# The last tile's gates stored in two halves: 64 tokens by SyncE, 64 by ScalarE in column chunks

## The chip, the core and the metric

The kernel runs on one core of one Trainium2 chip. The metric is the time of one execution on the device in microseconds, as the median of several runs. The core has TensorE (PE), VectorE (DVE), ScalarE (ACT), GpSimd (POOL) and SyncE (SP), each with its own instruction queue, and 16 DMA engines that all queues share. SyncE's and ScalarE's DMA instructions go through two DMA queues of their own, named q1 and q10 in the profile.

## The reference

One step of a hybrid encoder layer over 1024 prompt frames and 64 frames of a running stream: chunked band attention and retention, and then PEER, a retrieval over 128 x 128 single-neuron experts. Only PEER bears on the change:

```python
best_s, best_pos = lax.top_k(cand_s, P_TOPK)          # 16 experts for each of 8 heads
expert = jnp.take_along_axis(cand_i, best_pos, axis=-1)
gate = jax.nn.softmax(best_s, axis=-1)
a = jnp.einsum('td,thkd->thk', hb, expert_u[expert]).astype(jnp.float32)
act = (jax.nn.gelu(a, approximate=False) * gate).astype(hb.dtype)
return jnp.einsum('thk,thkd->td', act, expert_v[expert])
```

An expert's number is i * 128 + j. Every token has 128 pairs (expert, gate).

## The kernel before

The program is a row of stages: `project`, `mix`, `route`, `spread` and `experts`. Each stage gives each engine an instruction list of its own; a stage ends (`Stage.__exit__`) with a barrier of all engines, which an engine reaches when it has issued its last instruction. A DMA that is still under way doesn't hold the barrier, its issue does.

The first 448 tokens take their experts by rows, with gathers from DRAM (GpSimd fetches, VectorE multiplies), beside the dense work. The other 640 tokens (5 tiles of 128, `NTD`) are done densely: for each j from 0 to 127, all 128 experts (i, j) are applied to all 640 tokens, and the result is multiplied by a gate that is zero almost everywhere. These gates stand in DRAM as `gates[j][i][t]`, 128 x 128 x 640 numbers of 4 bytes, 42 MB.

`spread` makes them. For 8 tokens at a time (a step), VectorE makes two one-hot tables, ScalarE copies one of them to `rows`, TensorE multiplies them token by token into PSUM, and ScalarE copies the result into a tile `g[slot]` of [i, j, 128 tokens] (L1623), which adds 1 to `g_out`. A tile has 16 steps. There are two such tiles in SBUF: `g[0]` (spr_g in the trace) and `g[1]` (pass_g, as it is part of the memory that is handed over to `experts`). A full tile goes out by SyncE in one store of 8 MB (L1542); the last tile, the fifth, lies in `g[0]` and goes out by ScalarE behind its last copy, in four stores of 16, 16, 32 and 64 rows j (`CHUNKS`, L1634 to L1636), each with a semaphore of its own, `g_last[0..3]`. In a store, one (i, j) gives one run of 128 tokens, 512 bytes, so a store of n rows is 128 x n runs.

SyncE, when tiles 3 and 4 are stored (L1548, L1549), uses the free memory of `g[1]` for loads of the next stage: u of j = 0, 1 (2 x 512 KB), v of j = 0, 1 (2 x 512 KB), the accumulator's start `acc` (2560 KB), and the picks and their gates for the first 448 tokens (`load_picks`, three DMAs each, some 200 KB).

`experts` starts behind the barrier. TensorE multiplies u of a j with the tokens (`up`), ScalarE applies gelu, VectorE multiplies by the gates that SyncE has loaded (`load_g`, L1722; L1919), and the products go through v into `acc`. ScalarE rounds u and v (L1820, L1825) and GpSimd forms the remainders (L1760, L1765). What waits for the last tile's gates: SyncE's first gate load for `g_last[0]` (L1729) and its load of `own` for all four (L1738), ScalarE's first v for `g_last[0]` and `[1]`, GpSimd's fifth fetch for all four (L1789), since v, `own` and half of the ring of rows lie where `g[0]` lay. SyncE's u loads of j = 2, 3 wait for GpSimd (L1713).

Of the kernel before, what the change touches and what calls it, by code (L numbers as in the profile page):

```python
# [17 lines left out]
P = 128  # L18
# [29 lines left out]
NTD = TD // P  # L48
# [4 lines left out]
def at(start, size):  # L53

    return slice(start, start + size) if isinstance(start, int) else bass.ds(start, size)
# [1422 lines left out]
def block_of_u(d, j):  # L1478

    return d["u"][at(j, 1), :, :].rearrange("o p n -> p (o n)")  # L1480
# [7 lines left out]
def load_picks(eng, out, src, sem):  # L1488

    eng.dma_start(out[:, 0:N0].rearrange("p (t s) -> p t s", s=SLOTS),  # L1490
                  src[0:NS, :, :].rearrange("t p s -> p t s")).then_inc(sem, 16)
    for c in range(2):
        eng.dma_start(out[HS * c:HS * c + HS, N0:CHOSEN], src[NS, 0:HS, HS * c:HS * c + HS]).then_inc(sem, 16)


def spread(nc, d, o):

    B = 8
    BANKS = 4
    with Stage(nc, "spr") as s:  # L1500
        rt = s.sb("rt", [P, 3, NTD * P])
        place = s.sb("place", [P, 2, NTD * P], BF16)
        iota = s.sb("iota", [P, P])
        iotas = s.sb("iotas", [P, P, B], BF16)
        hot_i = s.sb("hot_i", [P, 2, P, B], BF16)
        places_j = s.sb("places_j", [P, B, P], BF16)
        hot_j = s.sb("hot_j", [P, 2, B, P], BF16)
        rows = s.sb("rows", [P, 2, B, P])
        cols = s.sb("cols", [P, 2, B, P])
        o.g0_base = nc.sbuf_base  # L1510
        g = s.sb("g0", [P, PK, P]), o.g1
        gp = s.pb("gp", [P, BANKS, B * P])
        rt_in, iota_set, tables = s.sem("rt_in"), s.sem("iota_set"), s.sem("tables")
        hot_i_ready, hot_j_ready = s.sem("hot_i_ready"), s.sem("hot_j_ready")
        rows_ready, cols_ready = s.sem("rows_ready"), s.sem("cols_ready")
        spread_ready, g_out = s.sem("spread_ready"), s.sem("g_out")
        g_stored = [s.sem("g_stored0"), s.sem("g_stored1")]

        FREE = 2
        block = s.block()  # L1520

        def tiles(eng, body):

            with eng.Fori(0, NTD // 2) as pair:
                body(2 * pair, 0, pair, P)
                body(2 * pair + 1, 1, pair, P)
            body(NTD - 1, 0, NTD // 2, P)

        def steps(t, n):

            return enumerate([t * (P // B) + q for q in range(n // B)])

        @block.sync
        def _(sp):
            sp.dma_start(rt[:, :, :], d["route"]).then_inc(rt_in, 16)
            sp.sem_inc(g_stored[0], 16)
            sp.sem_inc(g_stored[1], 16)

            def body(t, slot, pair, n):

                sp.wait_ge(g_out, t * (P // B) + n // B + BANKS)
                sp.dma_start(d["gates"].rearrange("j i t -> i j t")[:, :, at(t * P, n)],  # L1542
                             g[slot][:, :, 0:n]).then_inc(g_stored[slot], 16)

            with sp.Fori(0, NTD // 2) as pair:
                body(2 * pair, 0, pair, P)
                body(2 * pair + 1, 1, pair, P)
            sp.wait_ge(g_stored[0], 16 * (NTD // 2) + 16)  # L1548
            sp.wait_ge(g_stored[1], 16 * (NTD // 2) + 16)  # L1549
            for j in range(2):  # L1550
                sp.dma_start(o.u_raw[:, j, :], block_of_u(d, j)).then_inc(o.u_in[j], 16)
            for j in range(2):
                sp.dma_start(o.v_raw[:, j, :], block_of_v(d, j)).then_inc(o.v_in[j], 16)
            sp.dma_start(o.acc[:, :, :], d["x2"][S0:TOK, :].rearrange("(t p) e -> p t e", p=P)).then_inc(o.acc_in, 16)
            load_picks(sp, o.eid, d["eid"], o.eid_in)
            load_picks(sp, o.gate, d["gate"], o.gate_in)

        @block.gpsimd
        def _(pool):
            nc.gpsimd.iota(iota[:, :], [[1, P]], base=0, channel_multiplier=0,  # L1560
                           allow_small_or_imprecise_dtypes=True).then_inc(iota_set, 1)

        @block.vector
        def _(dve):
            dve.wait_ge(iota_set, 1)
            nc.vector.tensor_copy(iotas[:, :, :], iota[:, :].rearrange("p (k o) -> p k o", o=1).broadcast_to([P, P, B])
                                  ).then_inc(tables, 1)
            nc.vector.tensor_copy(places_j[:, :, :], iota[:, :].rearrange("p (o k) -> p o k", o=1).broadcast_to([P, B, P])
                                  ).then_inc(tables, 1)
            dve.wait_ge(rt_in, 16)  # L1570
            nc.vector.tensor_copy(place[:, :, :], rt[:, 0:2, :]).then_inc(tables, 1)
            dve.wait_ge(tables, 3)

            def body(t, slot, pair, n):
                for q, step in steps(t, n):
                    tok = t * P + q * B
                    nc.vector.tensor_tensor(hot_j[:, q % 2, :, :], places_j[:, :, :],
                                            place[:, 1, at(tok, B)].rearrange("p (b o) -> p b o", o=1).broadcast_to([P, B, P]),
                                            ALU.is_equal).then_inc(hot_j_ready, 1)
                    dve.wait_ge(rows_ready, step + 1)  # L1580
                    nc.vector.tensor_tensor(hot_i[:, q % 2, :, :], iotas[:, :, :],
                                            place[:, 0, at(tok, B)].rearrange("p (o b) -> p o b", o=1).broadcast_to([P, P, B]),
                                            ALU.is_equal).then_inc(hot_i_ready, 1)
                    dve.wait_ge(hot_j_ready, step + 1)
                    dve.wait_ge(spread_ready, step + 1)
                    nc.vector.tensor_tensor(cols[:, q % 2, :, :], hot_j[:, q % 2, :, :],
                                            rt[:, 2, at(tok, B)].rearrange("p (b o) -> p b o", o=1).broadcast_to([P, B, P]),
                                            ALU.mult).then_inc(cols_ready, 1)

            tiles(dve, body)  # L1590

        @block.tensor
        def _(pe):
            pe.sem_inc(spread_ready, FREE)

            def body(t, slot, pair, n):
                for q, step in steps(t, n):
                    pe.wait_ge(rows_ready, step + 1 + FREE)
                    pe.wait_ge(cols_ready, step + 1)
                    pe.wait_ge(g_out, step + 1)  # L1600
                    for b in range(B):
                        last = nc.tensor.matmul(gp[:, q % BANKS, b * P:(b + 1) * P], rows[:, q % 2, b, :], cols[:, q % 2, b, :],
                                                start=True, stop=True)
                    last.then_inc(spread_ready, 1)

            tiles(pe, body)

        @block.scalar
        def _(act):
            act.sem_inc(rows_ready, FREE)  # L1610
            act.sem_inc(g_out, BANKS)

            def body(t, slot, pair, n):

                act.wait_ge(g_stored[slot], 16 * pair + 16)
                def copy_rows(q, step):
                    act.wait_ge(hot_i_ready, step + 1)
                    act.wait_ge(spread_ready, step + 1)
                    nc.scalar.copy(rows[:, q % 2, :, :], hot_i[:, q % 2, :, :].rearrange("p k b -> p b k")).then_inc(rows_ready, 1)

                def gates_out(q, step):
                    act.wait_ge(spread_ready, step + 1 + FREE)
                    nc.scalar.copy(g[slot][:, :, at(q * B, B)],  # L1623
                                   gp[:, q % BANKS, :].rearrange("p (t j) -> p j t", t=B)).then_inc(g_out, 1)

                for q, step in steps(t, n):
                    copy_rows(q, step)
                    if q:
                        gates_out(q - 1, step - 1)
                gates_out(q, step)  # L1630

            tiles(act, body)
            act.wait_ge(g_out, NTD * (P // B) + BANKS)
            for (lo, hi), sem in zip(CHUNKS, o.g_last):  # L1634
                act.dma_start(d["gates"].rearrange("j i t -> i j t")[:, lo:hi, (NTD - 1) * P:NTD * P],
                              g[0][:, lo:hi, :]).then_inc(sem, 16)  # L1636


def experts(nc, d, h2, o):
# [491 lines left out]
```

## Time and profile before

| what | us |
|---|---|
| median of 3 runs | 3650.61 |
| lowest, highest | 3646.82, 3652.65 |
| the profiled execution | 3646.82 |
| its span in the trace | 3645.1 |
| `spread` runs from about | 1471 to 1735 |
| `experts` runs from about | 1736 to 3645 |
| TensorE, VectorE, ScalarE, GpSimd busy | 3326.1, 2508.0, 1083.5, 1763.8 |

The span is what the trace holds; 1.7 us of the execution's time lie around it. Times within the rows count from the start of the span. Busy time doesn't hold the instructions that issue a DMA; they stand in the timeline under names such as ACTq and SPq. The length of such a row is the time that its queue spent on the issue, and "us to landing" is counted from the start of the issue to the last byte's arrival.

### The profile page before, as it was taken

What the parts mean: (1) busy time and instruction counts of PE and PEld (TensorE: products, weight loads), DVE (VectorE), ACT (ScalarE), POOL (GpSimd) and SP (SyncE); (2) the same over time, 40 slices, a digit from 0 to 9 for tenths busy, and PEclk for the clock granted to TensorE, in tenths of its full rate; (3) what the DMA queues carried; (4) which work ended last, traced back from release to release, by engine and by line L of the source; (5) the groups of instructions that cost most, each with busy time, mean ns of one, the idle gap of its engine ahead of it and who ended that gap; (6) DMA issues with size and microseconds to landing.
All of it is one profiled execution on the core that took longest, in us unless ns stands there. A gap on an engine that the chain in (4) does not pass through costs nothing.

```text
span 3645.1 us, 51611 instructions
## 1 busy us (share of the span) xinstructions
PE 3326.1 (91%) x18470; PEld 2845.6 (78%) x18470; DVE 2508.0 (69%) x5406; ACT 1083.5 (30%) x1690; POOL 1763.8 (48%) x1339
## 2 busy tenths in 40 slices
PE   8999996999988995566899999999999999999998
PEld 6888884566657995565898888888888888888887
DVE  3111104443334999898488888889888899899998
ACT  3121112334321221798222222222222222222221
POOL 0000005232300554000577887878877777777785
PEclk9999997999999997899899999999999999999999
DMA  4222215222141000257899999999999899999997
GB/s 171 98 98 93 94 63 195 106 91 94 67 165 42 21 19 13 75 167 224 284 335 337 360 355 355 359 357 356 364 347 348 323 353 342 346 354 351 354 359 290
DMA packets 338483, 831.48 MB, mean 228 GB/s; under 512 B 25904, under 2 KB 132784, under 8 KB 336048
## 3 DMA queue, kind: packets, MB, share of 16 engines
q0 software_dynamic: 129024, 469.82, 34.8%
q1 hardware_dynamic: 165456, 314.88, 24.7%
q10 hardware_dynamic: 43872, 45.29, 3.6%
q8 instruction: 51, 0.84, 0.1%
q14 instruction: 80, 0.66, 0.1%
HBM read 741.09 MB, written 88.80 MB: 228 GB/s over the span
## 4 chain that ended last, share of the span: by engine, by line
PE 30%; DVE 17%; issue 4%; POOL 1%; another core or an unknown queue 1%; DVEq 0%; ACT 0%
PE exp_vp L2033 15%; PE exp_up L2016 14%; DVE exp_now L1962 10%; DVE pass_g L1933 3%; DVE pass_g L1955 1%; DVE exp_up L1919 1%; DVE exp_ring L1955 1%; DVE exp_am_lo L1924 1%; POOL exp_u_lo L1760 0%; POOL exp_v_lo L1765 0%; POOL exp_ring L1774 0%; DVE exp_now L1958 0%; POOL pass_g L1774 0%; DVEq L1961 0%
## 5 line engine op out<-in xcount | busy, mean ns | idle before, releaser
L2016 PE MATMUL exp_up<-dense_h_hi,exp_u_hi 128*128 128x320 f32 x2048 | 653.3, 319 | 85.9 <-DVE exp_am_lo L1924 54.9
L2016 PE MATMUL exp_up<-dense_h_lo,exp_u_hi 128*128 128x320 f32 x2048 | 636.6, 311 | 0.0
L2016 PE MATMUL exp_up<-dense_h_hi,exp_u_lo 128*128 128x320 f32 x2048 | 634.7, 310 | 0.0
L1933 DVE TENSOR_TENSOR pass_g<-pass_g,exp_vp 128x512 f32<-128x512 f32 x640 | 436.4, 682 | 199.0 <-PE exp_vp L2033 159.9
L2033 PE MATMUL exp_vp<-exp_v_hi,exp_am_hi 128*128 128x512 f32 x1280 | 505.8, 395 | 0.1
L2033 PE MATMUL exp_vp<-exp_v_hi,exp_am_lo 128*128 128x512 f32 x1280 | 505.1, 395 | 0.0
L2033 PE MATMUL exp_vp<-exp_v_lo,exp_am_hi 128*128 128x512 f32 x1280 | 504.1, 394 | 0.0
L2016 PEld LDWEIGHTS exp_up<-dense_h_hi,exp_u_hi 128*128 128x128 f32 x2048 | 388.7, 190 | 137.9 <-DVE exp_am_lo L1924 75.6
L1760 POOL TENSOR_TENSOR exp_u_lo<-pass_g,exp_u_hi 128x1024 fp32r<-128x1024 f32 x128 | 308.3, 2410 | 273.7 <-ACT exp_u_hi L1820 269.0
L2016 PEld LDWEIGHTS exp_up<-dense_h_lo,exp_u_hi 128*128 128x128 f32 x2048 | 388.0, 189 | 24.9
L2016 PEld LDWEIGHTS exp_up<-dense_h_hi,exp_u_lo 128*128 128x128 f32 x2048 | 388.2, 190 | 0.0
L1829 ACT ACTIVATE exp_up<-exp_up 128x320 f32<-128x320 f32 x256 | 108.0, 422 | 715.3 <-PE exp_up L2016 578.4
L1765 POOL TENSOR_TENSOR exp_v_lo<-pass_g,exp_v_hi 128x1024 fp32r<-128x1024 f32 x128 | 308.8, 2412 | 22.7 <-ACT exp_v_hi L1825 20.2
L1834 ACT CAST exp_am_hi<-exp_up 128x320 fp32r<-128x320 f32 x256 | 109.3, 427 | 684.9 <-DVE exp_up L1919 512.7
L340 PE MATMUL prj_zp<-prj_w_hi,prj_hT_hi 128*128 128x512 f32 x792 | 308.8, 390 | 0.0
L340 PE MATMUL prj_zp<-prj_w_lo,prj_hT_hi 128*128 128x512 f32 x792 | 308.1, 389 | 0.0
L1962 DVE SCALAR_TENSOR_TENSOR exp_now<-exp_ring,pass_g,exp_now 128x1024 f32<-128x1024 f32 x224 | 287.7, 1285 | 8.4
L1962 DVE SCALAR_TENSOR_TENSOR exp_now<-pass_g,exp_now 128x1024 f32<-128x1024 f32 x220 | 282.6, 1285 | 9.7 <-DVE exp_now L1962 0.9
L2033 PEld LDWEIGHTS exp_vp<-exp_v_lo,exp_am_hi 128*128 128x128 f32 x1280 | 242.0, 189 | 55.5
L340 PE MATMUL prj_zp<-prj_w_hi,prj_hT_lo 128*128 128x512 f32 x704 | 273.9, 389 | 0.0
L1420 PE MATMUL rt_qp<-rt_h2T,mid_late 128*128 128x128 f32 x2304 | 260.9, 276 | 9.2 <-DMA rt_h2T<-scratch_h2T 9.2
L1955 DVE CUSTOM_DVE_ANT_0 exp_ring<-exp_now,exp_ring 128x1024 f32<-128x1024 f32 x224 | 268.0, 1219 | 0.3 <-issue 0.2
(214 smaller groups left out, 6089.3 us busy)
## 6 DMA issues: line engine op xcount, KB each, us to landing
pass_g<-in_u SPq DMA_DIRECT2D x128, 512.0 KB
pass_g<-in_v SPq DMA_DIRECT2D x128, 512.0 KB
pass_g<-scratch_gates SPq DMA_DIRECT2D x128, 320.0 KB
scratch_z<-prj_zo ACTq DMA_DIRECT2D x33, 768.0 KB, 3.5
prj_w_raw<-in_w_in SPq DMA_DIRECT2D x44, 512.0 KB, 4.6
scratch_gates<-spr_g SPq DMA_DIRECT2D x2, 8192.0 KB, 30.5
scratch_gates<-pass_g SPq DMA_DIRECT2D x2, 8192.0 KB, 30.5
mix_zg<-scratch_z SPq DMA_DIRECT2D x9, 1024.0 KB
```

Source lines behind the costliest of these rows:

```text
L340: last = nc.tensor.matmul(zp[:, bank(i), :], hT[p][:, k, i * P:(i + 1) * P], (w_hi, w_lo)[q][:, slot, k, :], start=(k == 0 and n == 0), st ...
L1420: last = nc.tensor.matmul(qp[:, hc % 3, 0:P], wq[:, k, hc * PK:(hc + 1) * PK], h2T[:, t % 2, k, :], start=(k == 0), stop=(k == KD - 1))
L1760: nc.gpsimd.tensor_tensor(u[1][:, j % 2, :], u_raw[:, j % 2, :], u[0][:, j % 2, :].bitcast(F32), ALU.subtract).then_inc(u_lo_ready, 1)
L1765: nc.gpsimd.tensor_tensor(v[j // 2 % 2][1][:, j % 2, :], v_raw[:, j % 2, :], v[j // 2 % 2][0][:, j % 2, :].bitcast(F32), ALU.subtract).the ...
L1829: nc.scalar.activation(up[:, g, 0:GW], up[:, g, 0:GW], ACT.Gelu).then_inc(gelu_ready, 1)
L1834: nc.scalar.copy(am[0][:, half, o, cols(g)], up[:, g, 0:GW]).then_inc(am_hi_ready, 1)
L1919: V.tensor_tensor(up[:, g, 0:GW], up[:, g, 0:GW], gt[:, j % 2, cols(g)], ALU.mult).then_inc(prod_ready, 1)
L1933: V.tensor_tensor(acc[:, t, c], acc[:, t, c], vp[:, n % 4, :], ALU.add).then_inc(added, 1)
L1955: V.tensor_tensor_reduce(out=row(n), in0=now[:, :], in1=row(n), scale=1.0, scalar=0.0, op0=ALU.mult, op1=ALU.add, accum_out=dot[:, c:c + 1 ...
L1962: V.scalar_tensor_tensor(out=now[:, :], in0=row(n), scalar=dot[:, c:c + 1], in1=now[:, :], op0=ALU.mult, op1=ALU.add).then_inc(taken, 1)
L2016: last = nc.tensor.matmul(up[:, g, 0:GW], u[a][:, o, k * P:(k + 1) * P], h2[b][:, k, cols(g)], start=(k == 0 and n == 0), stop=(k == KD - ...
L2033: last = nc.tensor.matmul(vp[:, bank, :], am[b][:, 1 - half, o, t * P:t * P + P], v[1 - half][a][:, o, c], start=(o == 0 and n == 0), stop ...
```

## The change

The store of the last tile is cut in two by tokens. Its first 64 tokens, which the first 8 of its 16 steps make, are stored by SyncE in one DMA of all 128 rows j. This stands in SyncE's list behind the two u loads and ahead of the v loads, behind a wait for the eighth copy (`g_out` at 4 + 72). A new semaphore `g_half` takes its completion, and SyncE waits for it as its last instruction of the stage. ScalarE's four stores behind the last step are the same in number and rows, with only the last 64 tokens in them. A run of one (i, j) is now 64 tokens, 256 bytes, in all five stores. Nothing is changed in `experts`.

```diff
--- before.py
+++ after.py
@@ -1516,7 +1516,10 @@
         spread_ready, g_out = s.sem("spread_ready"), s.sem("g_out")
         g_stored = [s.sem("g_stored0"), s.sem("g_stored1")]
 
+        g_half = s.sem("g_half")
+
         FREE = 2
+        HALF = P // 2
         block = s.block()
 
         def tiles(eng, body):
@@ -1549,11 +1552,15 @@
             sp.wait_ge(g_stored[1], 16 * (NTD // 2) + 16)
             for j in range(2):
                 sp.dma_start(o.u_raw[:, j, :], block_of_u(d, j)).then_inc(o.u_in[j], 16)
+            sp.wait_ge(g_out, (NTD * P - HALF) // B + BANKS)
+            sp.dma_start(d["gates"].rearrange("j i t -> i j t")[:, :, (NTD - 1) * P:NTD * P - HALF],
+                         g[0][:, :, 0:HALF]).then_inc(g_half, 16)
             for j in range(2):
                 sp.dma_start(o.v_raw[:, j, :], block_of_v(d, j)).then_inc(o.v_in[j], 16)
             sp.dma_start(o.acc[:, :, :], d["x2"][S0:TOK, :].rearrange("(t p) e -> p t e", p=P)).then_inc(o.acc_in, 16)
             load_picks(sp, o.eid, d["eid"], o.eid_in)
             load_picks(sp, o.gate, d["gate"], o.gate_in)
+            sp.wait_ge(g_half, 16)
 
         @block.gpsimd
         def _(pool):
@@ -1632,8 +1639,8 @@
             tiles(act, body)
             act.wait_ge(g_out, NTD * (P // B) + BANKS)
             for (lo, hi), sem in zip(CHUNKS, o.g_last):
-                act.dma_start(d["gates"].rearrange("j i t -> i j t")[:, lo:hi, (NTD - 1) * P:NTD * P],
-                              g[0][:, lo:hi, :]).then_inc(sem, 16)
+                act.dma_start(d["gates"].rearrange("j i t -> i j t")[:, lo:hi, NTD * P - HALF:NTD * P],
+                              g[0][:, lo:hi, HALF:P]).then_inc(sem, 16)
 
 
 def experts(nc, d, h2, o):
```

## Rows read from the trace of the kernel before

**Rows 1.** The page: the span, and the chain that ended last, by line.

```profile
span 3645.1 us, 51611 instructions
...
PE exp_vp L2033 15%; PE exp_up L2016 14%; DVE exp_now L1962 10%; DVE pass_g L1933 3%; DVE pass_g L1955 1%; DVE exp_up L1919 1%; DVE exp_ring L1955 1%; DVE exp_am_lo L1924 1%; POOL exp_u_lo L1760 0%; POOL exp_v_lo L1765 0%; POOL exp_ring L1774 0%; DVE exp_now L1958 0%; POOL pass_g L1774 0%; DVEq L1961 0%
```

**Rows 2.** Stretches: length, busy PE, PEld, DVE, ACT, POOL, clock, DMA share, GB/s.

```profile
1722.00:1736.00 14.00, 0.00 (x0) 0.00 (x0) 0.00 (x0) 0.17 (x1) 0.00 (x0) 0.60 0.97 274
1736.00:1756.00 20.00, 16.65 (x96) 16.65 (x96) 2.98 (x6) 8.30 (x12) 7.74 (x4) 0.77 1.05 322
1765.00:1800.00 35.00, 35.00 (x196) 31.88 (x196) 16.30 (x29) 8.57 (x14) 17.34 (x14) 0.99 0.64 233
```

**Rows 3.** ScalarE's timeline, last tile: start, length, line, what [idle before].

```profile
1698.22 1.07 ACT L1623 COPY spr_g<-spr_gp 128x1024 f32<-128x1024 f32 x1
...
1720.56 1.01 ACT L1623 COPY spr_g<-spr_gp 128x1024 f32<-128x1024 f32 x1 [1.23 <-PE spr_gp L1602]
1721.60 13.32 ACTq L1635 DMA_DIRECT2D scratch_gates<-spr_g  x4
```

**Rows 4.** The same timeline in shorter windows: second, third and fourth store's issue.

```profile
1722.04 1.88 ACTq L1635 DMA_DIRECT2D scratch_gates<-spr_g  x1
1723.95 3.64 ACTq L1635 DMA_DIRECT2D scratch_gates<-spr_g  x1
1727.62 7.31 ACTq L1635 DMA_DIRECT2D scratch_gates<-spr_g  x1
```

**Rows 5.** DMA issues of L1635 in short windows: KB, us to landing.

```profile
scratch_gates<-spr_g ACTq DMA_DIRECT2D x1, 1024.0 KB, 5.2
...
scratch_gates<-spr_g ACTq DMA_DIRECT2D x1, 2048.0 KB, 13.9
...
scratch_gates<-spr_g ACTq DMA_DIRECT2D x1, 4096.0 KB, 28.6
```

**Rows 6.** SyncE's DMA queue in order of time: start, length of the issue.

```profile
1703.31 0.83 SPq L1551 DMA_DIRECT2D pass_g<-in_u  x2
1704.19 0.90 SPq L1553 DMA_DIRECT2D pass_g<-in_v  x2
...
1708.29 0.63 SPq L1490 DMA_DIRECT2D pass_g<-scratch_gate  x1
1708.96 5.51 SPq L1493 DMA_DIRECT2D pass_g<-scratch_gate  x2
1735.81 1.52 SPq L1722 DMA_DIRECT2D pass_g<-scratch_gates  x2
```

**Rows 7.** Timelines behind the barrier: TensorE, VectorE, SyncE, GpSimd.

```profile
1739.35 0.63 PE L2016 MATMUL exp_up<-dense_h_hi,exp_u_hi 128*128 128x320 f32 x1 [18.83 <-POOL exp_u_lo L1760]
...
1746.31 0.50 DVE L1919 TENSOR_TENSOR exp_up<-exp_up,pass_g 128x320 f32<-128x320 f32 x1 [29.46 <-ACT exp_up L1829]
...
1758.64 0.49 SPq L1741 DMA_DIRECT2D exp_own<-scratch_h  x1
...
1776.16 1.20 POOL L1774 DMA_INDIRECT pass_g<-in_u_rows,pass_g  x1 [0.18 <-issue]
```

**Rows 8.** DMA packets at 1468 to 1469, 1724 to 1734, 1748 to 1753 us.

```profile
DMA packets 400, 0.10 MB, mean 98 GB/s; under 512 B 400, under 2 KB 400, under 8 KB 400
...
q10 hardware_dynamic: 400, 0.10, 43.8%
...
DMA packets 5604, 2.85 MB, mean 285 GB/s; under 512 B 32, under 2 KB 5604, under 8 KB 5604
...
DMA packets 3395, 1.75 MB, mean 351 GB/s; under 512 B 0, under 2 KB 3394, under 8 KB 3394
```

**Rows 9.** DMA issues: SyncE's large gate load (L1490), us to landing.

```profile
pass_g<-scratch_gate SPq DMA_DIRECT2D x1, 192.0 KB, 10.5
```

**Rows 10.** DMA queues at 1743 to 1747: packets, MB, share of 16 engines.

```profile
q1 hardware_dynamic: 290, 1.05, 64.2%
q10 hardware_dynamic: 1006, 0.52, 42.8%
```


## The prediction

> **What bounds the kernel now.** I read the page first, for where the program stands when the changed stage ends [rows 1]: TensorE's two lines of the experts' loop make up 15% and 14% of the span in the chain that ended last, more than any other. That loop starts when the stage `spread` has ended, so anything that moves the end of `spread` moves the end of the kernel by as much, unless the first passes of the experts can absorb it.
>
> Second, the table of stretches [rows 2]. From 1722 to 1736 us TensorE and VectorE do nothing, ScalarE 0.17 us, and the DMA engines are busy at 0.97. The instructions of ScalarE say why [rows 3]: the last copy of gates ends at 1721.57; then its queue issues four stores (L1635) that take 13.32 us, and no other engine may pass the end of the stage before the last of them is issued. The first is issued in less than half a microsecond, the other three take 1.88, 3.64 and 7.31 us [rows 4]. Their landings [rows 5] lie 5.2 us (first), 13.9 (third) and 28.6 (fourth) behind their issues. So the second issue ends at 1722.04 + 1.88 = 1723.92, the first store lands at 1721.60 + 5.2 = 1726.8; the fourth issue ends at 1727.62 + 7.31 = 1734.93, the third store lands at 1723.95 + 13.9 = 1737.85. Both times an issue ends 2.9 us before the store ahead of it lands. I read this as: a queue takes a next instruction once all but the last 2.9 us of the one before it has been served. SyncE goes on at 1735.81 [rows 6], and the chain runs on through the first product of the experts at 1739.35 [rows 7].
>
> What counts is packets, not stores. A chunk of n rows of `gates` is 128 x n packets of 512 bytes (one row i, one j, 128 tokens), over 16 DMA engines: 128, 128, 256 and 512 packets each. In ten microseconds of it 5604 packets went [rows 8], which is 10 x 16 / 5604 = 28.6 ns for one. So 2.9 us are 101 packets, and before the stage can end, 512 - 101 = 411 packets of ScalarE's queue must have gone. 411 x 28.6 ns = 11.8 us, and with 1.5 us of start and landing (5.2 less 128 x 28.6 ns) that is the stall of 13.3.
>
> SyncE's queue has the same shape: its loads begin at 1703.31 and its last issue (the second of the two L1493 gate loads) ends at 1708.96 + 5.51 = 1714.47 [rows 6], 4.3 us ahead of the landing of the large gate load at 1708.29 + 10.5 = 1718.8 [rows 6, 9]. Today this is hidden: ScalarE works until 1721.57 anyhow.
>
> **The change, part by part.**
>
> *The first 64 tokens go by SyncE, between the u loads and the v loads.* Their gates are ready when the eighth copy of the last tile ends, 1698.22 + 1.07 = 1699.29 [rows 3]; but SyncE comes to that wait only after the store of the tile before and the two u loads, at 1703.31 + 0.83 = 1704.14 [rows 6]. So the added wait costs nothing, and the store starts five microseconds later than it could. It has half the bytes but as many packets as a whole tile: 128 x 128 of 256 bytes, 1024 for each DMA engine. Behind it on SyncE stand v (2), acc, eid (3) and gate (3), and all of them must be issued before the stage ends.
>
> *The last 64 tokens go by ScalarE.* Again the same number of packets as before, 128, 128, 256 and 512 for each DMA engine, now of 256 bytes.
>
> *The price of a packet of 256 bytes* decides everything. The nearest row is a store of 256-byte packets from the same queue, in `route`, at 1468 us: 400 packets (384 of data and 16 for the semaphore) kept the engines busy for 43.8% of 1 us [rows 8], 0.438 x 16 / 384 = 18.2 ns, or 17.5 if the semaphore's packets cost as much. It is short, 24 packets for each engine. The bounds: 28.6 ns, the 512-byte packet's [rows 8], if the number of packets is all that counts, and half of it, 14.3, if bytes are. A 512-byte stream also ran at 5 x 16 / 3394 = 23.6 ns later, at 1748 [rows 8], so packets can overlap. I take 18.0. The Trainium skill, page "DMA: Bandwidth & Descriptors", section "Specifications", asks for at least 512 B, since below that the engine does a read-modify-write; that speaks against this change, and the row at 1468 doesn't agree with it. By that rule a 256-byte packet costs no less than a 512-byte one, and the outcome is that of the second rival.
>
> *The sum.* The DMA engines now have no gap from 1704.8 on (1703.3 and the same 1.5 us), so what must be served before the stage ends can simply be added. In the kernel before, SyncE's last issue ends at 1714.47. Ahead of it now come 1024 packets: + 1024 x 18.0 ns = 18.4. ScalarE's 411 packets go through the same engines and must go too: + 411 x 18.0 ns = 7.4. Together 1714.5 + 18.4 + 7.4 = 1740.3 for the end of the stage, against 1734.9: **5.4 us later**.
>
> This holds if both queues come free together; I checked by stages. SyncE's loads move 5.1 MB between 1704.8 and 1718.8 (u and v 1 MB each, acc 2.6, eid and gate 0.4), so the two u take some 2.9 us and the half store starts near 1707.5. ScalarE's packets come from about 1722.8 on (1.2 of the 1.5 us behind the first issue). By then 15.3 / 0.018 = 850 of the 1024 are gone; the other 174 go beside as many of ScalarE's, 174 x 36 ns = 6.3, so the half store ends near 1729 and `g_half`, which the last added wait is for, is not the last to come. SyncE then still has 9.7 - 2.9 = 6.8 us of loads, ScalarE 237 packets or 4.3 us. When loads of SyncE ran beside stores of ScalarE, at 1743 to 1747, they had 64.2% (q1, SyncE's queue) and 42.8% (q10, ScalarE's) of the engines [rows 10]. That gives 6.8 / 0.642 = 10.6 and 4.3 / 0.428 = 10.0 us: 1739.7 and 1739.1. Both agree with the sum to within 1.2 us.
>
> *What hides what.* Spreading itself (TensorE, VectorE, ScalarE up to 1721.57) has no DMA in its chain: cost nothing. Behind the barrier SyncE's queue carries a tail of 4.3 us of loads that was done before, so the gates of j = 0 land later after the barrier: (4.3 + 0.8) / 0.642 = 8 us. They are wanted by the first product at 1746.31 [rows 7], 10.5 us after SyncE's first issue: hidden, with 2.5 us to spare; if the cover fails, up to 2 us more. The last store of ScalarE lands 1740.3 + (613 packets, 11 us, and the loads beside it) at about 1759 to 1760 in place of 1756.2; SyncE asks for it at 1758.6 + 5.4, GpSimd at 1776 + 5.4 [rows 7]. Both are later: nothing. The steady loop is shifted, not changed [rows 2]. TensorE stands idle before it; its granted clock is 0.60 on average in that stretch and 0.77 over the next 20 us, so partly the lower of its two levels, 1.2 GHz [rows 2]. The idle time grows from 19 to 24 us; I price that at 0 to 1 us.
>
> So the profiled execution, 3646.8 us with its span of 3645.1 (1.7 us around it), would become 3652.2. The median of the runs shown is 3650.6, 3.8 above that execution; forecast 3650.6 + 5.4 = **3656.0**.
>
> **Rivals.**
>
> 1. *The queues don't come free together* (slower). The price stands, but one queue is served first. If SyncE empties its queue before ScalarE's 411 packets are gone, its last 4.3 us come on top: + 9.7, 3660.3. If ScalarE is served first, its other 613 packets (11.0 us) come ahead of SyncE's last issue: + 16.4, 3667.0. With a share s for SyncE from 1729 on it reaches the first if 4.3 / (1 - s) is over 11.1 / s, so above 0.72, and the second if 15.3 / (1 - s) is under 6.8 / s, so below 0.31; at an even division SyncE is last at 1729.1 + 13.6 = 1742.7, + 7.8. For it: that division was seen with packets of 512 bytes only. Against: it comes out balanced from rows.
>
> 2. *A packet is a packet* (slower). At 28.6 ns: 1714.5 + 29.3 + 11.8 = 1755.6, + 20.7 us, 3671.3. Above 19.3 ns the loss passes 0.2%: 7.3 us = 5.4 + 1.9, and 1.9 / 1435 packets = 1.3 ns. For it: the 18.0 comes from 24 packets for each engine, not from 1024 written 320 KB apart. Against: the same row.
>
> 3. *Bytes alone count* (not slower). At 14.3 ns: 1714.5 + 14.6 + 5.9 = 1735.0, + 0.1 us, 3650.7. Even then nothing is won: the half store and the loads behind it have filled the room that ScalarE's shorter stores leave. For it: packets overlapped at 1748. Against: the 256-byte row.
>
> 4. *The stall is really halved* (faster): 13.3 / 2 = 6.7 us off, 3643.9. It needs SyncE to be free at 1728; but SyncE has 9.7 us of loads and the half store, 24 us together even at 14.3 ns, so 1729.1 with nothing at all from ScalarE. Hardly possible.
>
> **How the numbers follow.** Two measurements of this kernel can tell 0.2%, 7.3 us, from no change. Forecast 50% (own range + 3 to + 9, 3653.6 to 3659.6; about a sixth of it is above + 7.3), rival 1 24%, rival 2 12%, rival 3 10%, rival 4 and what I don't see 4%. Slower by over 0.2%: 8 + 24 + 12 = 44%. Within: 42 + 10 = 52%. Faster: 4%. The range from 3649 to 3668 leaves out rival 2 and rival 4.
>
> **What would show it.** The half store's issue at about 1704.2, its landing 25 us later; the first v load's issue lasting until about 1726 where it took 0.45; the four issues of L1635 together 18 to 19 us in place of 13.3; the first row of L1820 near 1741.2; packets of 256 bytes at 18 ns in the DMA view around 1715. Wrong if that price is over 20 or under 16, if the first product of the experts waits for `g_in`, or if the added distance at L1820 isn't there at the end.

## The result and the profile after

| | before | after |
|---|---|---|
| median of 17 runs each, us | 3648.37 (3645.05 to 3658.39) | 3659.83 (3651.91 to 3665.34) |
| ratio, 95% interval | | 1.0026 [1.0018, 1.0035] |
| profiled execution, us (its span) | 3646.82 (3645.1) | 3654.95 (3653.2) |
| end of the last gate copy, us | 1721.57 | 1727.60 |
| from there: ScalarE's last issue ends | 13.35 | 22.50 |
| from there: first rounding of u starts | 14.26 | 23.41 |
| from there: first gelu starts | 24.21 | 32.31 |
| from the first rounding of u to the end of the span | 1909.3 | 1902.2 |

By the ratio the change costs 0.26%, about 9.5 us; the two medians themselves lie 11.5 us apart. The predicted range, 3649 to 3668, held the 3659.83; the forecast of + 5.4 was too small, and its own range, + 3 to + 9, ended just short of the result. The last four rows of the table locate it. I count from the end of the last gate copy because everything up to there has the same instructions in both kernels, and yet ends 6.0 us later in the one profiled execution of after. Over the twelve kernels of this study that end lies anywhere from 1721.6 to 1730.3, and the stretch behind the first rounding takes 1902 to 1916 us (without the last two kernels, whose chip was faster), so neither the + 6.0 nor the - 7.1 of the last row can be put down to the change. What can is the stretch between: + 9.15 us. So 8.1 us of span are 6.0 + 9.15 - 7.1, and the 17 runs of each side, in which the rest averages out, show the 9.5.

ScalarE's timeline of after; the lines answer to [rows 3] and, from the shorter windows, to [rows 4]:

```profile
1726.59 1.01 ACT L1630 COPY spr_g<-spr_gp 128x1024 f32<-128x1024 f32 x1 [1.23 <-PE spr_gp L1609]
1727.63 22.47 ACTq L1642 DMA_DIRECT2D scratch_gates<-spr_g  x4
...
1733.12 10.19 ACTq L1642 DMA_DIRECT2D scratch_gates<-spr_g  x1
...
1751.01 1.99 ACT L1827 CAST exp_u_hi<-pass_g 128x1024 fp32r<-128x1024 f32 x2 [23.41 <-PEq L82]
```

The four issues take 22.47 us where they took 13.32, although each store has half the bytes. The third alone lasts 10.19 where it took 3.64.

SyncE's queue in order of time, against [rows 6]:

```profile
1710.27 0.42 SPq L1556 DMA_DIRECT2D scratch_gates<-spr_g  x1
1710.73 21.12 SPq L1559 DMA_DIRECT2D pass_g<-in_v  x2
1731.90 1.22 SPq L1560 DMA_DIRECT2D pass_g<-scratch_x  x1
...
1737.59 4.64 SPq L1493 DMA_DIRECT2D pass_g<-scratch_gate  x2
1750.99 1.52 SPq L1729 DMA_DIRECT2D pass_g<-scratch_gates  x2
```

The half store is issued in 0.42 us, and the v loads behind it are held up for 21.12. SyncE's last issue ends at 1737.59 + 4.64 = 1742.23, 8 us before ScalarE's at 1750.10. The queues did not come free together.

Why not is read from the DMA view of after in windows of 2 us (queue: packets, MB, share of 16 engines; q1 is SyncE's, q10 ScalarE's): 1730 to 1732, 1732 to 1734, 1736 to 1738, 1740 to 1742 and 1748 to 1750, in this order.

```profile
q1 hardware_dynamic: 1385, 0.35, 77.4%
q10 hardware_dynamic: 321, 0.08, 18.1%
...
q10 hardware_dynamic: 1347, 0.34, 85.7%
q1 hardware_dynamic: 3, 0.00, 0.1%
...
q1 hardware_dynamic: 207, 0.73, 97.2%
q10 hardware_dynamic: 52, 0.01, 2.9%
...
q1 hardware_dynamic: 190, 0.78, 94.4%
q10 hardware_dynamic: 189, 0.05, 10.6%
...
q10 hardware_dynamic: 2266, 0.58, 127.4%
```

The first pair is the end of the half store, with ScalarE's first packets beside it. Then SyncE's queue moves nothing for two microseconds: its next loads had been held until the store had nearly gone, and their packets come only from about 1734.4, nearly 4 us after the issue of the first v load had ended; why so late no run here shows. From 1736 on SyncE's queue is full beside ScalarE's, and the engines take at most one packet of ScalarE's for one of SyncE's: 52 for 207 in the first two microseconds, then one for one (190 : 189). As SyncE's are 4-KB packets and ScalarE's 256 bytes, SyncE gets 94% of the time. Only when its loads are through, near 1747, does ScalarE's queue run alone, at 2266 packets in 2 us.

Behind the barrier: the first product of the experts in VectorE's timeline (answers to [rows 7]), and from the table of stretches the idle stretch and the 20 us behind it (answer to [rows 2]).

```profile
1760.44 0.50 DVE L1926 TENSOR_TENSOR exp_up<-exp_up,pass_g 128x320 f32<-128x320 f32 x1 [37.55 <-ACT exp_up L1836]
```

```profile
1728.00:1751.00 23.00, 0.00 (x0) 0.00 (x0) 0.00 (x0) 0.00 (x0) 0.00 (x0) 0.56 1.05 304
1751.00:1771.00 20.00, 15.91 (x96) 15.64 (x96) 3.04 (x7) 9.19 (x14) 8.60 (x4) 0.82 0.77 213
```

The product is released by the gelu, which ran 1759.91 to 1760.33, not by the gates. And TensorE lost nothing for its longer idle time: 0.82 of the full clock over the 20 us behind the barrier where it was 0.77.

### The profile page after: what moved, and what is told of

Read it like the earlier page. It is cut to its first block, busy times and chain, and to the rows that moved or that the text cites. A ratio compares the mean times of both kernels' runs of the same rounds, so it can differ in the third digit from the quotient of the medians.

```text
span 3653.2 us, 51613 instructions
## 1 busy us (share of the span) xinstructions
PE 3324.4 (91%) x18470; PEld 2844.5 (78%) x18470; DVE 2507.5 (69%) x5406; ACT 1083.2 (30%) x1690; POOL 1763.9 (48%) x1339
## 4 chain that ended last, share of the span: by engine, by line
PE 26%; DVE 20%; issue 4%; another core or an unknown queue 1%; POOL 1%; DMA 0%; DVEq 0%; ACT 0%
PE exp_vp L2040 13%; PE exp_up L2023 12%; DVE exp_now L1969 11%; DVE pass_g L1940 3%; DVE pass_g L1962 2%; DVE exp_ring L1962 2%; DVE exp_up L1926 2%; DVE exp_am_lo L1931 1%; POOL exp_u_lo L1767 0%; DMA pass_g<-in_u_rows,pass_g 0%; POOL exp_v_lo L1772 0%; POOL exp_ring L1781 0%; DVE exp_now L1965 0%; DVEq L1968 0%
## 5 line engine op out<-in xcount | busy, mean ns | idle before, releaser
L1772 POOL TENSOR_TENSOR exp_v_lo<-pass_g,exp_v_hi 128x1024 fp32r<-128x1024 f32 x128 | 308.7, 2412 | 20.5 <-ACT exp_v_hi L1832 18.2
L1962 DVE CUSTOM_DVE_ANT_0 pass_g<-exp_now,pass_g 128x1024 f32<-128x1024 f32 x224 | 268.2, 1219 | 2.2 <-DMA pass_g<-in_u_rows,pass_g 1.5
```

The source lines that it names most:

```text
L1772: nc.gpsimd.tensor_tensor(v[j // 2 % 2][1][:, j % 2, :], v_raw[:, j % 2, :], v[j // 2 % 2][0][:, j % 2, :].bitcast(F32), ALU.subtract).the ...
L1962: V.tensor_tensor_reduce(out=row(n), in0=now[:, :], in1=row(n), scale=1.0, scalar=0.0, op0=ALU.mult, op1=ALU.add, accum_out=dot[:, c:c + 1 ...
```

## The experiments

All are measured by the same distances as above; "ratio" is against the kernel before on the same chip in the same session. A single run is given where there is no interval.

| kernel | ratio or single run | last ScalarE issue | first u rounding | first gelu |
|---|---|---|---|---|
| before | | 13.35 | 14.26 | 24.21 |
| after | 1.0026 [1.0018, 1.0035] | 22.50 | 23.41 | 32.31 |
| no half store | 0.9992 [0.9976, 1.0007] | 9.50 | 10.40 | 20.5 |
| half store only | 1.0055 [1.0038, 1.0071] | 26.19 | 27.09 | 35.9 |
| loads later | 1.0003 [0.9988, 1.0017] | 15.97 | 16.88 | 26.0 |
| quarter store | 3650.25, before 3647.66 | 18.24 | 19.14 | 28.1 |
| loads first | 3659.42, before 3647.00 | 21.01 | 26.31 | 35.5 |
| acc in parts | 3674.15, before 3647.00 | 17.15 | 38.90 | 48.6 |
| before, two issues later | 0.9990 [0.9979, 1.0000] | 17.53 | 3.25 | 18.9 |
| after, two issues later | 3651.42, before 3647.00 | 27.59 | 17.44 | 28.9 |
| fourth issue behind the gelu | 0.9972 [0.9961, 0.9982] | 17.52 | 3.26 | 12.05 |
| the same, loads ahead | 0.9967 [0.9955, 0.9979] | 17.47 | 3.25 | 12.6 |

### The two halves apart

**Without the half store** (the first 64 tokens of the last tile are filled from `z` early in the stage; the tile's own gates for them are left out):

```diff
-            sp.wait_ge(g_out, (NTD * P - HALF) // B + BANKS)
-            sp.dma_start(d["gates"].rearrange("j i t -> i j t")[:, :, (NTD - 1) * P:NTD * P - HALF],
-                         g[0][:, :, 0:HALF]).then_inc(g_half, 16)
```

> SyncE's half store is left out (those 64 tokens' places in the gates are filled with numbers of z long before, so the output differs); ScalarE's four stores of 64 tokens stay. Distance from the end of the last gate copy to the end of ScalarE's last issue: 13.4 us before, 22.5 after the change. Theory A (DMA packets of the two queues go by turns, so 4-KB loads of SyncE starve ScalarE's 256-byte packets) and theory B (all packets simply add up, whatever the division): 411 packets of 18.4 ns and 1.5 us, 9.1 us; the kernel 4 us faster than before. Theory C (ScalarE's stores of 256 bytes are themselves dear, 28 ns and more): 13.3 us or more, no faster than before.

**With the half store, to a spare tensor, and ScalarE's stores of all 128 tokens as before:**

```diff
-            sp.dma_start(d["gates"].rearrange("j i t -> i j t")[:, :, (NTD - 1) * P:NTD * P - HALF],
+            sp.dma_start(d["spare"].rearrange("j i t -> i j t")[:, :, (NTD - 1) * P:NTD * P - HALF],
                          g[0][:, :, 0:HALF]).then_inc(g_half, 16)
...
-                act.dma_start(d["gates"].rearrange("j i t -> i j t")[:, lo:hi, NTD * P - HALF:NTD * P],
-                              g[0][:, lo:hi, HALF:P]).then_inc(sem, 16)
+                act.dma_start(d["gates"].rearrange("j i t -> i j t")[:, lo:hi, (NTD - 1) * P:NTD * P],
+                              g[0][:, lo:hi, :]).then_inc(sem, 16)
```

> SyncE's half store is made as in the changed kernel, only into a spare tensor, and ScalarE stores all 128 tokens as before. The distance of 13.4 us before and 22.5 after: A and B: 22.5 + 411 x (28.6 - 18.4 ns) = 26.7 us, so SyncE's part alone costs 13.3 us, and the kernel is 13 us slower than before. C: SyncE's store would cost little, 15 us at most, kernel within 2 us of before.

ScalarE's timeline, without the half store:

```profile
1723.07 9.47 ACTq L1641 DMA_DIRECT2D scratch_gates<-spr_g  x4
1733.44 1.99 ACT L1826 CAST exp_u_hi<-pass_g 128x1024 fp32r<-128x1024 f32 x2 [10.40 <-PEq L82]
```

and with the half store only:

```profile
1722.24 26.16 ACTq L1642 DMA_DIRECT2D scratch_gates<-spr_g  x4
```

The shorter stores alone shorten the stall by 13.35 - 9.50 = 3.85 us; the half store alone lengthens it by 12.84. Together + 8.99, and the change as a whole shows + 9.15: in the stage the two add up. In the whole time they don't: the first is - 0.08% and can't be told from nothing; the second is + 0.55%, 14 to 26 us, more than the 12.8 of the stage and more than the + 0.26% of the whole change, which I don't explain. The one-for-one division shows in this kernel too, from 1730 to 1735 us:

```profile
q1 hardware_dynamic: 453, 1.72, 84.4%
q10 hardware_dynamic: 525, 0.27, 19.6%
```

### What stands behind the half store on SyncE

**`acc` and the picks are loaded in the experts, behind the fourth u load:**

```diff
-            sp.dma_start(o.acc[:, :, :], d["x2"][S0:TOK, :].rearrange("(t p) e -> p t e", p=P)).then_inc(o.acc_in, 16)
-            load_picks(sp, o.eid, d["eid"], o.eid_in)
-            load_picks(sp, o.gate, d["gate"], o.gate_in)
...
             load_u(3, 1)
+            sp.dma_start(o.acc[:, :, :], d["x2"][S0:TOK, :].rearrange("(t p) e -> p t e", p=P)).then_inc(o.acc_in, 16)
+            load_picks(sp, o.eid, d["eid"], o.eid_in)
+            load_picks(sp, o.gate, d["gate"], o.gate_in)
```

> The changed kernel with acc and the six loads of picks moved from SyncE's list ahead of the barrier to behind its first gate and u loads in the experts. A: ScalarE's packets are no longer held up, what must go ahead of the stage's end is u, half store, v and 411 packets: 15 to 16 us in place of 22.5, a drop of 7. B: only the 3.4 us by which these loads were short of 18.8: a drop to 15.4 too, but from a kernel that B can't explain at 22.5. C: no drop, 22 us. Whole kernel by A: 5 us faster than the changed one if the later loads are hidden in the experts' first passes, so 4 us slower than before.

**The half store stands behind all of SyncE's loads** (its three statements are moved from ahead of the v loads to ahead of `sp.wait_ge(g_half, 16)`):

> The changed kernel with SyncE's half store behind its loads in place of between them. SyncE's loads are then off the way by the time ScalarE stores, but the half store, started 4 us before ScalarE's, shares packet for packet with them: it lands some 31 us after the last gate copy, and the wait for g_half, which cost nothing in the changed kernel, becomes what ends the stage: first u rounding at 30 to 32 us in place of 23.4. If the division went by bytes or by order of issue it would land near 20, and the stage would end at 17 to 20 us.

ScalarE's timeline with `acc` and the picks later, then of the kernel with the loads first:

```profile
1725.85 15.94 ACTq L1639 DMA_DIRECT2D scratch_gates<-spr_g  x4
1742.70 1.99 ACT L1827 CAST exp_u_hi<-pass_g 128x1024 fp32r<-128x1024 f32 x2 [16.88 <-PEq L82]
```

```profile
1722.37 20.98 ACTq L1642 DMA_DIRECT2D scratch_gates<-spr_g  x4
1748.65 1.99 ACT L1827 CAST exp_u_hi<-pass_g 128x1024 fp32r<-128x1024 f32 x2 [26.31 <-PEq L82]
```

With 3 MB of loads taken from between, the stall falls by 6.5 us and most of the loss is gone: these loads were what ScalarE's packets waited for. With the loads first they are through in time, but then the half store itself is last: issued 6.7 us before the last copy's end, it lands 32.1 us later, 25.4 behind that end, and the barrier opens at once. The first rounding of u comes at 26.31 us, earlier than the 30 to 32 expected, and still later than the 23.41 of after. Its DMA view from 1728 to 1736 us, with 256-byte packets in both queues:

```profile
q1 hardware_dynamic: 3643, 0.93, 51.7%
q10 hardware_dynamic: 3142, 0.80, 44.6%
```

Packets of the same size from two full queues are shared about evenly, 1.16 : 1. Where the sizes are the same, number and time can't be told apart; that it is the number that is shared comes from this view together with the 190 : 189 of packets of 4 KB and of 256 bytes. Neither of the two orders of SyncE's queue that were tried saves the change.

### The price of a packet

**The half store takes only 32 of the 64 tokens** (128-byte packets, the same number of them; the gates of the other 32 are left out: a store early in the stage, not shown in the cut, puts numbers of `z` there, and the first of the two waits is for it):

```diff
-            sp.dma_start(d["gates"].rearrange("j i t -> i j t")[:, :, (NTD - 1) * P:NTD * P - HALF],
-                         g[0][:, :, 0:HALF]).then_inc(g_half, 16)
+            sp.wait_ge(g_half, 16)
+            sp.dma_start(d["gates"].rearrange("j i t -> i j t")[:, :, (NTD - 1) * P:(NTD - 1) * P + HALF // 2],
+                         g[0][:, :, 0:HALF // 2]).then_inc(g_half, 16)
...
-            sp.wait_ge(g_half, 16)
+            sp.wait_ge(g_half, 32)
```

> SyncE's store has 32 tokens in place of 64: as many packets, of 128 bytes (the other 32 tokens are left to numbers of z, so the output differs). If the number of packets alone sets the price, the store still lands 22.2 us behind its issue. If a packet costs a fixed part and one by bytes, as 18 ns at 256 and 28 ns at 512 bytes say, it is 13 ns, the store lands 17 to 18 us behind its issue and the distance is 18 in place of 22.5. If below some size a packet gets dearer again, over 22.

The DMA view of it from 1713 to 1721 us:

```profile
DMA packets 10846, 1.41 MB, mean 177 GB/s; under 512 B 10844, under 2 KB 10844, under 8 KB 10844
```

and the one of after, from 1719 to 1726 us and from 1714 to 1716:

```profile
DMA packets 6094, 1.58 MB, mean 226 GB/s; under 512 B 6092, under 2 KB 6092, under 8 KB 6092
...
DMA packets 2161, 0.57 MB, mean 286 GB/s; under 512 B 2155, under 2 KB 2155, under 8 KB 2161
```

A packet of 128 bytes costs 8 x 16 / 10844 = 11.8 ns, one of 256 bytes 7 x 16 / 6092 = 18.4 ns, one of 512 bytes 28.6 [rows 8]. Twice the bytes cost 1.56 times as much each time: neither a fixed price for a packet nor bytes alone, and no jump below 512 bytes. Halving the tokens of a store halves its bytes and saves only a third of its time. As expected from such prices, the store of 128-byte packets landed 17.5 us behind its issue, and the distance was 18.24.

### A load in small parts

**`acc` is loaded in five parts of 512 KB, each waited for**, so that SyncE's queue never has more than 8 packets for each engine outstanding:

```diff
-            sp.dma_start(o.acc[:, :, :], d["x2"][S0:TOK, :].rearrange("(t p) e -> p t e", p=P)).then_inc(o.acc_in, 16)
+            for t in range(NTD):
+                sem = acc_part if t < NTD - 1 else o.acc_in
+                sp.dma_start(o.acc[:, t, :], d["x2"][S0 + t * P:S0 + t * P + P, :]).then_inc(sem, 16)
+                sp.wait_ge(sem, 16 * (t + 1) if t < NTD - 1 else 16)
```

> The changed kernel with acc loaded in five parts of 8 packets for each DMA engine, each issued when the one before has landed. It asks how the engines divide two queues. By turns, one packet each whenever both have some: a part lands 2.9 us behind its issue (8 x (159 + 18) ns and 1.5 us). In the order in which packets were handed over, with some 100 of ScalarE's standing ahead: a part lands 4 us or more behind its issue, ScalarE gets most of the engines meanwhile, and its last issue comes at 16 to 19 us after the last gate copy in place of 22.5.

The parts' line:

```profile
DMA to landing us min/median/max: 3.3/6.6/8.9
```

and the DMA issues and ScalarE's timeline:

```profile
pass_g<-scratch_x SPq DMA_DIRECT2D x5, 512.0 KB, 6.6
...
1725.85 17.12 ACTq L1646 DMA_DIRECT2D scratch_gates<-spr_g  x4
1764.72 1.99 ACT L1831 CAST exp_u_hi<-pass_g 128x1024 fp32r<-128x1024 f32 x2 [38.90 <-PEq L82]
```

ScalarE's issues come through 5.3 us earlier than in after. SyncE's last issue ends 37.8 us behind the last copy (1762.44 + 1.14, less 1725.82) where it ended 14.6 behind it, so SyncE is last and the kernel loses. It is the opposite end of the same balance: a queue with few packets outstanding comes last. A strict turn of one packet each would have let 8 packets land in 2.9 us; they took 6.6 in the middle. Both signs of the other idea, that packets go in the order in which they were handed over, came in: over 4 us to landing, and ScalarE's last issue at 17.15, within 16 to 19. But that idea gave only a lower bound, and nothing here works out the 6.6 or 8.9 from it. So "one for one" holds for two full queues, and how the engines pick when one is short is not settled by these runs.

### Taking the issues out of the barrier

**The kernel before, with the third and fourth store issued in the experts, behind the second rounding of u:**

```diff
-            for (lo, hi), sem in zip(CHUNKS, o.g_last):
+            for (lo, hi), sem in zip(CHUNKS[:2], o.g_last):
...
+            o.g0 = g[0]
...
             high_u(1, 1, 0)
+            for (lo, hi), sem in zip(CHUNKS[2:], g_last[2:]):
+                act.dma_start(d["gates"].rearrange("j i t -> i j t")[:, lo:hi, (NTD - 1) * P:NTD * P],
+                              o.g0[:, lo:hi, :]).then_inc(sem, 16)
             gelu(0, 0)
```

> The kernel before, with one edit: ScalarE issues only the first two of its four stores (16 + 16 rows) ahead of the barrier, and the other two (32 and 64 rows) in the experts, behind its two u roundings and ahead of its first gelu. If the end of the stage hangs on the issue of the last store alone, ScalarE's first u rounding comes 3 to 4 us after the last gate copy in place of 14.3, the first gelu 14 us after it in place of 24.2, since the two issues fit in the idle time ahead of it, and the whole kernel is 8 to 10 us faster than before. If something else lets the experts start no earlier (the first gate loads, which then share the DMA engines with all four stores), the first gelu still comes at 20 us or later and the kernel gains under 3 us.

**The same edit on the kernel after:**

> The same edit made to the changed kernel. SyncE's last load was issued 14.6 us after the last gate copy there, ScalarE's last store at 22.5. So SyncE now sets the end of the stage: first u rounding 15 to 16 us after the copy in place of 23.4, and no better than the kernel before, 14.3: the added 1024 packets stand in SyncE's way too. If only ScalarE's stores were the trouble, it would come at 3 to 4 us.

ScalarE's timeline of the first of the two:

```profile
1727.30 1.04 ACT L1821 CAST exp_u_hi<-pass_g 128x1024 fp32r<-128x1024 f32 x1 [3.25 <-PEq L82]
...
1730.11 11.47 ACTq L1893 DMA_DIRECT2D scratch_gates<-spr_g  x1
1741.62 1.28 ACT L1830 ACT_TABLE_LOAD   x1 [12.32 <-issue]
1742.91 0.42 ACT L1830 ACTIVATE exp_up<-exp_up 128x320 f32<-128x320 f32 x1
```

The barrier opens 11 us earlier, and half of it is given back: the fourth issue lasts 11.47 us, the first gelu stands behind it on ScalarE and comes 5.3 us earlier, not 11. The whole kernel gains 0.1%, with an interval that ends at nothing, where 8 to 10 us were expected. On the kernel after the same edit leaves SyncE's own loads as the last to come before the barrier: the first u rounding moves from 23.41 only to 17.44, still 3.2 us later than in before.

**The kernel before, with the third store behind the second rounding and the fourth behind the first gelu** (`store_gates(c)` issues the store of chunk c; ahead of the barrier ScalarE issues only the first two, as above):

```diff
             high_u(0, 0, 0)
             high_u(1, 1, 0)
+            store_gates(2)
             gelu(0, 0)
             high_am(0, 0, 0, 0, 0)
+            store_gates(3)
             gelu(0, 1)
```

> The kernel before, with ScalarE's third store issued behind its two u roundings in the experts, as in the earlier run, and the fourth only behind the first gelu and rounding of a product. In the earlier run the issue of the fourth store held ScalarE for 11.5 us and stood in the chain that ended last. If that was what gave the gain back, the first gelu comes 13 to 15 us after the last gate copy (18.9 there, 24.2 before), the fourth issue takes under 3 us, and the kernel is 7 to 9 us faster than before. If what is late next is SyncE's loads behind the wait for all four stores, it is no faster than the earlier run, 3 to 4 us.

**And with SyncE's next gate loads ahead of its wait for the last stores:**

```diff
             load_g(3, 1)
+            load(4, 0)
             for sem in g_last[1:]:
...
+            load(5, 1)
-            with sp.Fori(2, NQ) as q:
+            with sp.Fori(3, NQ) as q:
```

> The same, and SyncE's loads of u, v and gates for j = 4 moved ahead of its wait for the last three of the four stores (the rows it reads belong to the first). If that wait holds the experts up once they start 9 us earlier, this is 2 to 4 us faster than the other; if not, the same within 1 us.

ScalarE's timeline of the first of the two:

```profile
1731.27 1.04 ACT L1821 CAST exp_u_hi<-pass_g 128x1024 fp32r<-128x1024 f32 x1 [3.26 <-PEq L82]
...
1740.06 0.42 ACT L1830 ACTIVATE exp_up<-exp_up 128x320 f32<-128x320 f32 x1 [4.71 <-PE exp_up L2024]
...
1741.14 4.39 ACTq L1892 DMA_DIRECT2D scratch_gates<-spr_g  x1
```

The gelu is now released by its product and not by an issue, 12.05 us behind the last copy where it was 24.21; the fourth issue lasts 4.39 us in place of 11.47, since it starts 7 us after the third issue has ended and no longer right behind it; under 3 was expected, and the second gelu still stands 4.01 us behind this issue. The first product can be computed while the stores run, and the stall that the change wanted to shorten is mostly off the path. The median is 3615.08 us against 3625.41 of before on this chip (15 runs), 0.28% less; the version with the loads ahead has 3614.48, and the two can't be told apart. Both beat before. After wasn't run on this chip; where it was, it was slower than before.

## Why the prediction was right and wrong

**Right: what the stage waits for.** The barrier waited for issues, not for work, and each queue holds its next instruction until the one before has nearly gone: in after ScalarE's fourth issue ends at 1750.10 and the third store lands at 1733.12 + 18.9 = 1752.0, so the issue ends 1.9 us ahead of the landing, where it was 2.9 us in the kernel before. What isn't right is the fixed 101 packets, which came from dividing the time up to the landing by a price. Counted in the DMA views from ScalarE's first issue up to the end of the fourth, 6914 packets of its queue had gone in before and 7202 in after, of the 8240 of the first three stores (8192 and 16 for each semaphore). So 83 were left for each engine in before and 65 in after. At the ends of the second and third issue of after it was 53 and 95. The 411 packets of the sum should have been about 430 before and 447 after.

**Right: the price of a packet**, the number the prediction called decisive: 18.4 ns against 18.0, taken from 24 packets for each engine. That it came out so close is in part luck, since short stretches of this same run gave 14.1 to 14.9. Rival 2 (28.6 ns) falls with it, and rival 3 (14.3 ns) as the price of the half store; ScalarE's last packets did run at 14.1. The Trainium skill, page "DMA: Bandwidth & Descriptors", section "Specifications", says that a transfer needs at least 512 B for the full rate, since the engine does a read-modify-write below that. The traces agree that smaller packets move fewer bytes: 285 GB/s with 512 bytes, 226 with 256, 177 with 128. What isn't borne out is what the prediction drew from it, that a 256-byte packet costs no less than one of 512: 18.4 and 11.8 ns are both less than 28.6. Whether the engine reads before it writes no run here shows.

**Right: the half store's place.** Its wait cost nothing; it was issued between u and v and landed 22.2 us later (25 predicted; its first packets ran at 2 x 16 / 2155 = 14.9 ns). `g_half` was not the last to come.

**Right: what is hidden.** The product found its gates there, although they came later. The clock term had the wrong sign: the first 72 products took 12.40 us where they took 13.45, so - 1.05 and not 0 to + 1. That is one profiled execution against another, and I don't rest anything on it.

**Wrong: that the queues come free together.** The sum of + 5.4 holds only then. I took the division from [rows 10], 64.2 : 42.8, and got 10.6 and 10.0 us for the two queues. In those four microseconds SyncE's queue gave 290 packets, 18 for each engine, which was all that it had: what was left of its gate and u loads. It gave them at 73, 72, 80 and 65 a microsecond while ScalarE's gave 233, 262, 193 and 318, so with few packets in hand it got less than one for one. I read this as the division between two full queues. In after both queues were full, and SyncE had 94.4% against 10.6%. So SyncE came free first, at 14.6 us behind the last copy (18.1 predicted), with all of its remaining 4.3 us of loads served ahead of ScalarE's packets, which came free at 22.50 (17.5 predicted). That is rival 1's first case, priced at + 9.7, and + 9.15 was measured. The prediction gave the share from which it decides (0.72) and had the right price beside it; what it lacked was the question whether the row showed a queue that was limited by the engines. The experiments bear it out from both sides: with the 3 MB of loads behind the barrier the stall is 6.5 us shorter, and with `acc` in small parts ScalarE is first and SyncE last.

**The edit as a whole** costs in the stage what its parts cost, + 12.84 for the half store and - 3.85 for the shorter stores. The step that sinks the change is that the same number of packets goes twice, with half the bytes each: 2048 packets for each engine at 18.4 ns are 37.7 us, where 1024 at 28.6 were 29.3, and the queue in which the second half was put was not free but carried loads that the same barrier waits for.

**Open:** by what rule the DMA engines divide themselves when one queue is short; why packets of 256 bytes run now at 18.4 ns and now at 14.1; how many packets may be left when the next issue ends (53 to 95 here); why the half store alone costs 20 us in the whole time and 13 in the stage; and the spread of several microseconds, from run to run and kernel to kernel, in stretches with the same instructions.

## What to carry to other kernels

Splitting a strided store along its contiguous axis halves its bytes but not its packets, and the packets fill the queue: count them, with a measured price for each size, before such a split. When a stage's end waits for DMA issues, the cure is not to make the transfers smaller but to issue the last ones behind the barrier, each at a point where the one before it has nearly gone and its engine has nothing waiting. And before a share of the DMA engines is read as a division between queues, ask whether both queues were full: small packets beside large ones then get next to nothing, here a tenth of the time.

## What was not expected of the hardware

- Two full queues share the DMA engines by packets, not by time: 190 : 189 packets in 2 us, with 94.4% of the time for the 4-KB packets and 10.6% for those of 256 bytes (together 105%, so some of the packets overlap), and 453 : 525 with 4 KB beside 512 bytes. Four microseconds earlier in after it was 207 : 52, so even that wasn't always reached.
- A queue that has few packets outstanding gets less than its turn: loads of 8 packets for each engine took 6.6 us in the middle, up to 8.9.
- Packets of 256 bytes from one queue cost 18.4 ns in a long run, but 14.9 in the 2 us right behind the loads, and 2 x 16 / 2266 = 14.1 ns at the end of ScalarE's stores. The price taken from a short stretch can be off by a quarter.
